# Mixer: third scores ahead of the first turn of probabilities, two turns in a row, then the first values; pooling product amid the value products

### What is the reference?

```python
h = x @ w_in[l]
u_pool, c_q, c_kv, k_pe = h[..., :o0], h[..., o0:o1], h[..., o1:o2], h[..., o2:]
y_pool = pool_mixer(u_pool, pool_w[l], pool_scale[l])     # window means minus u, a 64 x 64 product for each group
# mla_mixer: q and k of 6 heads (128 + 64 rotary), v of 128 a head
s = einsum('bqhd,bkhd->bhqk', qb, k) * scale
s = where(chunk_mask, s, NEG_INF)
p = softmax(s, axis=-1)
o = einsum('bhqk,bkhd->bqhd', p, v)
y_mix = concatenate([y_pool, y_mla], axis=-1) @ w_out[l]
x = layer_norm(ALPHA * x + y_mix, ln_g[l, 1], ln_b[l, 1])
```

### What does the change do?

The first `pt` and the first `pv` come after the third `score`, the second `pt` comes right behind the first, and VectorE makes the low part of the first values in a step `split` of its own, after `scale` 2. The pooling product is issued after the second of the four value products instead of after the fourth. What VectorE and ScalarE do for it keeps its place in their streams.

```diff
     MLA_BEGIN = [("score", 0), ("exp", 0), ("score", 1), ("exp", 1), ("scale", 0), ("scale", 1), ("fill", "pt0"),
-                 ("pt", 0), ("score", 2), ("pv", 0), ("pt", 1), ("exp", 2), ("scale", 2)]
+                 ("score", 2), ("pt", 0), ("pt", 1), ("exp", 2), ("pv", 0), ("scale", 2), ("split", 0)]
...
-        plan.section(("v", l), [ITEM] * 3 + [UI])
-        plan.section(("pool", l), [[("pool", l)]])
+        plan.section(("v", l), [ITEM] * 2 + [[("pool", l)], ITEM, UI])
...
                     reach(last, ("item", m + i), *([("unit", n)] if i == 3 else []))
-                pe.wait_ge(pooled, l + 1)
-                pe.wait_ge(small_landed, 16 * SMALL)
-                for t in range(2):
-                    last = nc.tensor.matmul(pool_bank[:, t, :], pw[:, l, t, :], poolM[:, t, :],
-                                            start=t == 0, stop=True, skip_group_check=True)
-                reach(last, ("pool", l))
+                    if i == 1:
+                        pool_product(l)
...
+            def pool_product(l):
+
+                pe.wait_ge(pooled, l + 1)
+                pe.wait_ge(small_landed, 16 * SMALL)
+                for t in range(2):
+                    last = nc.tensor.matmul(pool_bank[:, t, :], pw[:, l, t, :], poolM[:, t, :],
+                                            start=t == 0, stop=True, skip_group_check=True)
+                reach(last, ("pool", l))
...
+                def split_values(pr):
+
+                    split_tiles(("pv", l, pr), mixT[:, 2 + 2 * pr:4 + 2 * pr])
+
...
                     elif step == "pv":
-                        split_tiles(("pv", l, pr), mixT[:, 2 + 2 * pr:4 + 2 * pr])
+                        if pr > 0:
+                            split_values(pr)
+                    elif step == "split":
+                        split_values(pr)
```

More of the change, by code:

```diff
@@ L246, in trunk @@
                     plan.section(("wout", l), [UNIT_] * 2)
-            elif step not in ("exp", "scale"):
+            elif step not in ("exp", "scale", "split"):
                 plan.section((step, l, i), {"score": [[("score", l, i)]], "pt": [ITEM] * 2, "pv": [ITEM]}[step])
```

### What did one profiled run look like?

How to read it: one execution, slowest core, us unless ns; L and a number is a source line. 1 busy time by engine, 2 the same in 40 slices (tenths; PEclk the granted TensorE clock), 3 DMA queues, 4 the chain that set the end, 5 groups by cost and what they waited for, 6 DMA issues and landing times.

```text
span 1079.9 us, 16337 instructions
## 1 busy us (share of the span) xinstructions
PE 1070.6 (99%) x5516; PEld 919.2 (85%) x5516; DVE 866.5 (80%) x1498; ACT 535.8 (50%) x757; POOL 85.8 (8%) x141
## 2 busy tenths in 40 slices
PE   9999999999999999999999999999999999999997
PEld 7888888999998888888888888889989988888885
DVE  6988777887855898878688887878888668887885
ACT  6544443666544644444455444435665545444442
POOL 0015001220000000000000000001300000000000
PEclk9999999999999999999999999999999999999999
DMA  9876775456564486666557666654465644866641
GB/s 322 282 232 189 211 227 155 135 152 196 162 227 153 137 259 210 194 202 187 160 184 248 204 193 196 194 153 143 139 199 159 224 161 140 267 192 199 187 144 39
DMA packets 155443, 203.96 MB, mean 189 GB/s; under 512 B 12961, under 2 KB 134049, under 8 KB 155393
## 3 DMA queue, kind: packets, MB, share of 16 engines
q1 hardware_dynamic: 151088, 192.55, 56.8%
q0 software_dynamic: 3488, 9.97, 3.7%
q10 hardware_dynamic: 816, 0.79, 0.2%
HBM read 202.22 MB, written 1.05 MB: 188 GB/s over the span
## 4 chain that ended last, share of the span: by engine, by line
PE 98%; DVE 1%; issue 0%; ACT 0%; POOL 0%; DVEq 0%; POOLq 0%; ACTq 0%
PE ps L624 95%; PE ps L707 1%; PE ps L1154 0%; PE ps L1121 0%; DVE w_lo L1502 0%; PE ps L878 0%; PE ps L965 0%; PE ps L1018 0%; DVE x L1654 0%; DVE x L1630 0%; PE ps L1002 0%; DVE tmp L1641 0%; POOL x L1949 0%; PE ps L1082 0%; DVE st L1731 0%
## 5 line engine op out<-in xcount | busy, mean ns | idle before, releaser
L1502 DVE TENSOR_TENSOR w_lo<-raw,w_hi 128x1024 fp32r<-128x1024 f32 (+2 forms) x246 | 298.7, 1225 | 48.6 <-ACT w_hi L1222 46.3
L1222 ACT CAST w_hi<-raw 128x1024 fp32r<-128x1024 f32 (+2 forms) x246 | 253.0, 1045 | 163.6 <-PE ps L624 152.2
L624 PE MATMUL ps<-w_hi,xT 128*128 128x512 f32 (+1 forms) x912 | 287.4, 390 | 0.2
L624 PEld LDWEIGHTS ps<-w_hi,xT 128*128 128x128 f32 x912 | 171.4, 188 | 36.4 <-issue 1.9
L1568 DVE STREAM_TRANSPOSE hidden_T<-ev 32x128 f32<-32x128 f32 x624 | 188.8, 303 | 11.2
L624 PE MATMUL ps<-w_hi,mixT 128*128 128x512 f32 x688 | 197.8, 390 | 0.0
L624 PE MATMUL ps<-v_flat,xT 128*128 128x512 f32 (+1 forms) x660 | 177.0, 389 | 0.0
L624 PE MATMUL ps<-w_lo,xT 128*128 128x512 f32 (+1 forms) x456 | 175.2, 388 | 0.0
L1222 ACT CAST v_flat<-raw 128x1024 fp32r<-128x1024 f32 (+1 forms) x114 | 118.5, 1048 | 82.0 <-PE ps L624 80.2
L624 PEld LDWEIGHTS ps<-w_hi,mixT 128*128 128x128 f32 x688 | 128.5, 188 | 26.3
L624 PEld LDWEIGHTS ps<-v_flat,xT 128*128 128x128 f32 x660 | 123.8, 188 | 25.4 <-DVE cqp L1502 0.2
(11 more groups left out here) (191 smaller groups left out, 1248.6 us busy)
## 6 DMA issues: line engine op xcount, KB each, us to landing
raw<-in_ffn_w SPq DMA_DIRECT2D x350, 256.0 KB, 3.6
raw<-in_ffn_w SPq DMA_DIRECT2D x88, 512.0 KB, 4.2
raw<-in_mem_wkv SPq DMA_DIRECT2D x32, 512.0 KB, 4.8
raw<-in_w_out SPq DMA_DIRECT2D x16, 512.0 KB, 5.0
raw<-in_mem_wq SPq DMA_DIRECT2D x16, 512.0 KB, 4.1
raw<-in_mem_wo SPq DMA_DIRECT2D x16, 512.0 KB, 6.6
gb<-in_ln_g POOLq DMA_DIRECT2D x16, 256.0 KB, 5.4
gb<-in_ln_b POOLq DMA_DIRECT2D x16, 256.0 KB, 4.9
```

The lines of the kernel that those rows point to most:

```text
L624: return nc.tensor.matmul(dst, stand, move, start=start, stop=stop, skip_group_check=True)
L1222: nc.scalar.copy(slot_hi[slot[n]][:, 0:size], raw[:, n % RAW, 0:size]).then_inc(hi_done, 1)
L1502: nc.vector.tensor_tensor(slot_lo[slot[n]][:, s], raw[:, n % RAW, s], slot_hi[slot[n]][:, s].bitcast(F32), ALU.subtract).then_inc(lo_done, 1)
```

### What were the times without the change?

| what | value |
|---|---|
| time, median of 3 | 1081.43 us |
| the profiled execution, its own time / its span | 1081.66 us / 1079.9 us |
| TensorE matmul busy | 1070.6 us (99%) |
| VectorE busy | 866.5 us (80%) |
| ScalarE busy | 535.8 us (50%) |
| chain of waits that ended last | TensorE 98%, VectorE 1% |
| mean granted TensorE clock | 0.998 of full speed |

### What did the forecast say?

TensorE, busy 99% of the span, was taken to set the time, so waits are paid in full: 1081.43 + 9.2 (waits) - 0.8 (gains) = 1089.8 us, with 1087.3 to 1092.3 us in 8 of 10 cases.

### Did it help?

Slower: a run takes 1.1% more time than it did.

The change makes the kernel slower: 1093.02 us (median of 4 runs, 1092.61 to 1093.60) against 1081.44 us for the kernel before, beside it on the same chip. The ratio is 1.0108, with a 95% interval of 1.0096 to 1.0119. The forecast was 1089.8 us, with a range up to 1092.3 us: the direction was right, and the time lies 0.7 us above the range.

A forecast was written before the change was run, and what follows sets the result against it.

The forecast's parts named there:

- a chain from the start of the first turn: Mixer, each layer: weight cast, split, third maxima and low part take 5.86 us, where two turns cover 1.26 us.
- 4.6 us was forecast: TensorE's wait before the first values, in each layer: about 4.6 us, 9.2 us in all.
- The gains: Fewer switches between f32 and fp32r, pooling result earlier, a short wait in the second layer: together some 0.8 us, an estimate.
- the earlier pooling product: One of the small gains: the pooling result comes 0.8 us earlier.
- the short wait before layer 1's second values: One of the small gains: a short wait in the second layer, without a size of its own.
- A lower granted clock behind the new idle time: TensorE's clock after the new wait: would push against the faster case, given no size.
- the sum: Whole kernel: 1081.43 + 9.2 - 0.8 = 1089.8 us.
- its waits of 9.2 us: TensorE's waits before the first values, both layers: about 4.6 us each, with nothing later giving them back.

### Why was the prediction right in kind and too low in size?

**The main cause.** The change puts VectorE's masks and maxima of the third scores, and the weight split that its stream does ahead of them, in front of the low part of the first turned probabilities. That split needs a weight cast that ScalarE makes only after the first turn. TensorE's first value product needs that low part, and waits 4.45 us for it in each layer; behind the wait its granted clock is at half speed for 5.8 us in layer 0 and 4.6 us in layer 1. Of the 11.6 us lost, the two waits are 8.9 us and the low clock is 4.0 us; some 1.2 us came back elsewhere. With VectorE's low part alone put back ahead of the third scores, TensorE's order left as changed, the kernel took 1082.5 us in place of 1093.0 us.

**What was right: the path and its length.** The prediction built a chain from the start of the first turn: 1.52 us to the weight cast, 1.13 us to the split, 2.81 us for split and maxima, 0.4 us for the low part, 5.86 us in all. The trace after has 1.37, 1.11, 2.81 and 0.47 us for the same four, 5.76 us in all (245.41 to 251.17), and a wait of 4.45 us where 4.6 us was forecast. Casting the weight unit earlier, on ScalarE alone, cut the wait to 1.62 us and the time to 1083.5 us, so both halves of that chain are real.

**What was right: little comes back.** The gains were put at 0.8 us. In each layer the stretch from the turned queries to the fill is 0.34 us shorter, which goes with the earlier pooling product, and the short wait before layer 1's second values is gone (0.22 us by the profile before). With the pooling product moved alone the kernel took 1080.7 us, 0.6 us under the one before, within the interval. TensorE's new order brought nothing beyond that: with VectorE's low part put back ahead of the third scores the kernel took 1082.50 us, 1.76 us more than with the pooling product moved alone.

**The step that failed: the clock, named but left out of the sum.** The prediction had "A lower granted clock behind the new idle time would push the other way", without a size, and bounded the range as if it were worth 2.5 us at most. It was worth 4.0 us: with the wait filled by unused matmuls, and nothing else changed, the kernel took 1089.04 us, which is the 1089.8 us of the sum within 0.8 us. The rest of the sum was near: its waits of 9.2 us were 8.9 us, and its gains of 0.8 us were about 1.2 us (the two mixers of the kernel with the filled wait are 4.13 and 3.55 us longer than before, by starts, which is 7.7 us for 8.9 us of waits).

By starts in the traces, the stretch from the first values to the second is 2.58 us longer with the low clock than without in layer 0 (9.56 against 6.98 us), and 2.11 us in layer 1 (6.10 against 3.99 us). The 4.7 us of the two are more than the 4.0 us of the times; 0.46 us of the difference lies in the first 12 us of the profiled executions, where TensorE reached the same eight matmuls at 11.49 us in the change's and at 11.95 us in the one with the filled wait (12.23 us in the one before). Why these starts differ stays open.

No row of the mixer before could have told this size, since TensorE had no long wait there and its clock was 1.00. The term could only have been an estimate, but with 4.6 us of idle time forecast in each layer it belonged in the sum and in the range. The Trainium skill ("TensorE: Matmul & The Clock Gate", section "What's actually happening") says that an idle TensorE is given 1.2 GHz and a busy one 2.4 GHz; the trace agrees, with 0.50 and 1.00. The same page, section "HAM oscillation — how this bites in real kernels", puts the price at half of the time spent at the low level; an estimate by that is 2.9 us for the 5.8 us of low clock behind the wait in layer 0 and 2.3 us for the 4.6 us in layer 1, where the comparison of the two traces gives 2.58 us and 2.11 us.

**The ledger of layer 0, by starts in the two traces,** from the turned queries, the six transpositions ahead of the value products (229.42, then 228.60), to the second values (254.84, then 260.73): 25.42 us before and 32.13 us after, 6.71 us more. The wait is 4.45 us of it, the first values at low clock 0.87 us (2.12 against 1.25 us), the fill behind them 1.60 us (7.44 against 5.84 us), the stretch with the pooling product -0.34 us, and 0.13 us are left. Layer 1 adds 5.66 us (a shift of 5.98 us at its turned queries, 11.64 us at its third turn). The two layers add up to 12.4 us, and the span grew by 11.5 us, because this execution was 0.82 us ahead at the turned queries of layer 0, 0.74 us of it from the first 12 us. Behind the mixer of layer 1 nearly nothing came back: the last shift, the span's, is 11.5 us.

### What carries over to other kernels?

When one list of steps drives several in-order engines, a step moved for one engine moves for all: follow the moved step in each stream and ask what now stands ahead of it, such as weight work done ahead, which may itself wait for a third engine. Here putting one engine's part back won 10.4 of 11.6 us while the order on TensorE stayed.

When a change puts a long idle stretch into a TensorE that ran without any (4.45 us here; one of 1.8 us left the clock full), put two terms in the sum: the wait, and the work behind it at half the clock. A wait that can't be removed may be worth filling with matmuls of no use: that gave 4.0 us here.

### What did the runs show of the hardware?

- Idle time of TensorE of about 0.7 us (in the filled wait) and 1.8 us (247.13 to 248.91, by starts, with the early cast) left the granted clock at 1.00; idle time of 4.45 us brought it to 0.50 in both layers, already before the work resumed (0.55 on average from 250.00 to 251.17 us in layer 0, 0.83 from 799.00 to 800.00 us in layer 1).
- The low level outlasts the wait: the clock was 0.50 until about 256.9 us in layer 0, 5.8 us after the matmuls had begun again, and until about 806.5 us in layer 1, 4.6 us after.
- A transposition in f32 started every 0.11 us and a 256-column fp32r product every 0.12 us at full clock; the first values took 1.7 times as long at the low one (2.12 against 1.25 us), not twice.
